# Four consecutive rows of a K or V page to one partition, in the sample attention of a decoder layer

### Which function is being tuned?

```python
past_k = cache_k[l][page_table].reshape(n_dec, n_pages * PAGE_SIZE, FOX_HEADS, FOX_DH)
past_v = cache_v[l][page_table].reshape(n_dec, n_pages * PAGE_SIZE, FOX_HEADS, FOX_DH)
...
kk = jnp.concatenate([pk, k_f], axis=1)
vv = jnp.concatenate([pv, v_f], axis=1)
lf_all = jnp.concatenate([plf.astype(jnp.float32), logf], axis=1)
D = jnp.cumsum(lf_all, axis=1)
...
s = jnp.einsum('bqhd,bkhd->bhqk', qb, k, preferred_element_type=jnp.float32) * scale
s = s + jnp.transpose(dqb, (0, 2, 1))[..., None] - dk_t
mask = k_pos[None, :] <= qpb[:, None]
s = jnp.where(mask, s, -jnp.inf)
p = jax.nn.softmax(s, axis=-1)
return jnp.einsum('bhqk,bkhd->bqhd', p.astype(v.dtype), v)
```

### Which lines change?

A page is seen as 32 groups of four consecutive rows. Each group, 8 KB that are contiguous in the cache, goes to one partition, so a page fills 32 partitions of four tiles, and four pages fill the four tiles of one half. Column `q` of tile `j` is then row `j` of group `q` of that half. The bias is put in the same order when it is split into its two parts, so the two passes of VectorE become six with a strided read. Since a half is only filled by four pages, four pages of the first sequence are loaded early instead of six, and the other four after the end of prompt attention. The number of transfers and their bytes stay.

```diff
--- before.py
+++ after.py
@@ -571,6 +571,21 @@
                 return 1536 + 512 * a, n
             return 1024 * (a % 2) + (0 if n <= 512 else 512 - n // 2), n
 
+        ROWS = 4
+
+        def page_home(dst, t):
+
+            part = P // ROWS
+            at, half = part * (t % ROWS), ROWS * (t // ROWS)
+            return dst[at:at + part, half:half + ROWS, :].rearrange("p a b -> p (a b)")
+
+        def page_rows(src, page):
+            return src[bass.ds(page, 1), :, :].rearrange("a (p j) n -> p (a j n)", j=ROWS)
+
+        def key_order(ap):
+
+            return ap[:, 0:PAST].rearrange("p (h q j) -> p h j q", q=P, j=ROWS)
+
         def by_batch(ap):
 
             return ap.rearrange("p (b l) -> p b l", l=LS)
@@ -618,8 +633,7 @@
                     load(U_HG + i, (U_HG + i) % 2, w_in_v[:, :, off + P * h:off + P * h + P])
 
             def load_page(page, dst, src, landed, t):
-                sp.dma_start(dst[:, t, :], src[bass.ds(page[t], 1), :, :].rearrange("a p n -> p (a n)"))\
-                    .then_inc(landed[t // (NPG // 2)], 16)
+                sp.dma_start(page_home(dst, t), page_rows(src, page[t])).then_inc(landed[t // (NPG // 2)], 16)
 
             def load_pages(page, dst, src, landed, part):
                 for t in range(NPG // 2 * part, NPG // 2 * part + NPG // 2):
@@ -636,7 +650,7 @@
             sp.wait_ge(qk_split, G)
             sp.wait_ge(new_stashed, G)
             sp.wait_ge(tok_copied, 6 * G)
-            for t in range(6):
+            for t in range(ROWS):
                 load_page(page, sK, ck_v, sk_landed, t)
             sp.dma_start(k_sample[0].rearrange("b l h d -> (b l) (h d)"), k_new_tok[:, :]).then_inc(rows_stored, 16)
             sp.dma_start(v_sample[0].rearrange("b l h d -> (b l) (h d)"), v_new[:, :]).then_inc(rows_stored, 16)
@@ -647,7 +661,7 @@
                 .then_inc(rows_stored, 16)
             sp.wait_ge(pv_done, NT * G)
             sp.wait_ge(kv_stored, 32 * G)
-            for t in range(6, NPG):
+            for t in range(ROWS, NPG):
                 load_page(page, sK, ck_v, sk_landed, t)
             page = page_numbers(1)
             for e in order:
@@ -884,8 +898,7 @@
                     if after and t % 4 == 0:
                         pool.wait_ge(spv_half, 2 * b + (t // 4 - 1))
                         past_waits(pool, "pool")
-                    pool.dma_start(sV[:, t, :], cv_v[bass.ds(page[t], 1), :, :].rearrange("a p n -> p (a n)"))\
-                        .then_inc(sv_landed[t // 4], 16)
+                    pool.dma_start(page_home(sV, t), page_rows(cv_v, page[t])).then_inc(sv_landed[t // 4], 16)
 
             value_pages(0)
             with pool.Fori(1, NB) as b:
@@ -1647,9 +1660,15 @@
             phase_end(dve, "dve", 2)
 
 
-            v.tensor_copy(d_two[0:TS, :], d_past)
+            past_of = [d_two[i * TS:i * TS + TS, 0:PAST].rearrange("p (h j q) -> p h j q", j=ROWS, q=P) for i in range(2)]
+            new = slice(PAST, PAST + LS)
+            v.tensor_copy(d_two[0:TS, new], d_past[:, new])
+            for half in range(2):
+                v.tensor_copy(past_of[0][:, half], key_order(d_past)[:, half])
             dve.drain()
-            v.tensor_sub(d_two[TS:2 * TS, :], d_past, d_two[0:TS, :].bitcast(F32))
+            v.tensor_sub(d_two[TS:2 * TS, new], d_past[:, new], d_two[0:TS, new].bitcast(F32))
+            for half in range(2):
+                v.tensor_sub(past_of[1][:, half], key_order(d_past)[:, half], past_of[0][:, half].bitcast(F32))
             dve.wait_ge(pool_zeroed, 3)
 
             def queries(b):
```

### What does the profiler show before the change?

The page is one execution under the profiler, slowest core; times in us unless marked ns, Lnnn a source line. Parts: engine busy times, 40 slices in busy tenths (PEclk is TensorE's granted clock), DMA queues, the critical chain, the costliest instruction groups (busy, mean ns, idle before and its releaser), DMA issues.

```text
span 1921.6 us, 36540 instructions
## 1 busy us (share of the span) xinstructions
PE 1830.4 (95%) x14184; PEld 1652.7 (86%) x14184; DVE 1048.1 (55%) x1719; ACT 783.0 (41%) x1353; POOL 245.9 (13%) x387
## 2 busy tenths in 40 slices
PE   4999999789999999999999999999999999999997
PEld 2778878567898898888888779999999999999996
DVE  4654344553544443412111465777787878595967
ACT  4545445333332332211111334545455554545453
POOL 2221021233110111111110061000000020000001
PEclk9999999899999999999999999999999999999998
DMA  8111012496121122433332743342334363334333
GB/s 292 34 46 46 23 46 73 145 326 222 45 57 46 33 67 68 122 109 110 116 102 67 213 134 99 89 111 80 97 89 109 82 154 91 89 89 110 89 89 94
DMA packets 225687, 197.07 MB, mean 103 GB/s; under 512 B 11929, under 2 KB 198602, under 8 KB 224522
## 3 DMA queue, kind: packets, MB, share of 16 engines
q1 hardware_dynamic: 205776, 138.77, 24.8%
q0 software_dynamic: 16880, 50.61, 9.0%
q10 hardware_dynamic: 2890, 5.73, 0.8%
HBM read 176.01 MB, written 19.06 MB: 102 GB/s over the span
## 4 chain that ended last, share of the span: by engine, by line
PE 86%; DVE 4%; DMA 3%; issue 2%; ACT 2%; POOL 1%; PEld 1%; POOLq 0%; DVEq 0%; ACTq 0%; SPq 0%; PEldq 0%
PE psum L283 25%; PE psum L2600 20%; PE psum L2611 17%; PE psum L2479 5%; PE psum L2527 4%; PE psum L2230 2%; PE psum L2217 2%; PE psum L2291 1%; DMA work<-in_cache_k 1%; PE psum L2297 1%; PE psum L2452 1%; DMA work<-in_cache_v 1%; PE psum L2192 1%; PE psum L2193 1%; DMA mix<-in_x_prompt 1%
## 5 line engine op out<-in xcount | busy, mean ns | idle before, releaser
L2600 PE MATMUL psum<-h_hi,region_r 128*128 128x272 f32 x2048 | 344.1, 288 | 0.0
L2611 PE MATMUL psum<-region_r 128*128 128x272 f32 x2688 | 339.6, 288 | 0.6 <-DVE region_r L1994 0.3
L2611 PEld LDWEIGHTS psum<-region_r 128*128 128x128 f32 x2688 | 337.9, 188 | 1.5 <-DVE region_r L1994 0.6
L1951 DVE TENSOR_TENSOR region_r<-region,region_r 128x512 fp32r<-128x512 f32 x352 | 242.2, 690 | 153.0 <-ACT region_r L1345 150.7
L2600 PEld LDWEIGHTS psum<-h_hi,region_r 128*128 128x128 f32 x2048 | 291.3, 188 | 0.3 <-DVE region_r L1951 0.2
L1345 ACT ACTIVATE region_r<-region 128x512 fp32r<-128x512 f32 x352 | 220.5, 628 | 170.9 <-PE psum L2611 139.7
L283 PE MATMUL psum<-h_hi,w_hi 128*128 128x288 f32 (+1 forms) x1056 | 238.7, 334 | 1.8 <-issue 1.1
L283 PE MATMUL psum<-h_hi,w_lo 128*128 128x288 f32 (+1 forms) x1056 | 233.9, 330 | 0.0
L283 PE MATMUL psum<-h_lo,w_hi 128*128 128x288 f32 (+1 forms) x1056 | 233.8, 330 | 0.0
L2600 PE MATMUL psum<-h_lo,region_r 128*128 128x272 f32 x1024 | 211.9, 288 | 0.0
L283 PEld LDWEIGHTS psum<-h_hi,w_hi 128*128 128x128 f32 x1056 | 159.2, 188 | 26.7 <-issue 11.3
(11 more groups left out here) (390 smaller groups left out, 2525.0 us busy)
## 6 DMA issues: line engine op xcount, KB each, us to landing
region<-in_w_mlp_up SPq DMA_DIRECT2D x64, 512.0 KB, 5.4
region<-in_w_mlp_down SPq DMA_DIRECT2D x64, 512.0 KB, 5.2
w_raw<-in_w_in SPq DMA_DIRECT2D x44, 512.0 KB, 3.9
work<-in_cache_k SPq DMA_DIRECT2D x64, 256.0 KB, 5.8
work<-in_cache_v POOLq DMA_DIRECT2D x64, 256.0 KB, 4.9
work<-in_ada_w POOLq DMA_DIRECT2D x32, 512.0 KB, 4.4
work<-in_ada_w SPq DMA_DIRECT2D x8, 1024.0 KB, 18.1
out<-work POOLq DMA_DIRECT2D x12, 512.0 KB, 4.0
```

Source lines behind the costliest of these rows:

```text
L1951: v.tensor_sub(ring_lo[n % RING], weight_of(n), ring_hi[n % RING].bitcast(F32)).then_inc(mw_lo, 1)
L2600: last = mm(outs[half], w[n % RING][:, k, :], m[:, 4 * part + k, at:at + H], start=(part == 0 and k == 0 and w is ring_hi and m is h_hi), ...
L2611: done = mm(job_bank(FIRST_BANK[q] + i), w[n % RING][:, k, :], m[k][:, at, :], start=(k == 0 and w is ring_hi and m is high), stop=(k == 3 ...
```

### How long did it take before?

| | |
|---|---|
| time, median of 3 | 1922.39 us (1921.6 to 1923.84) |
| the profiled execution | 1923.12 us, span 1921.6 us |
| mean granted TensorE clock | 0.987 |
| TensorE matmul busy | 1830.4 us (95%) |
| VectorE, ScalarE, GpSimd busy | 1048.1, 783.0, 245.9 us |
| HBM read | 176.01 MB |
| loads of K and of V pages | 64 and 64, 256 KB each |

### What did the forecast say?

Transfers were taken to set the pace in sample attention (DMA share 0.98 to 0.99). Slower pages, +16 us, and the bias passes, +1 us, summed to 1939 us as likeliest, range 1913 to 1968.

### Faster or slower?

Slower: a run takes 2.4% more time than it did.

The changed kernel took 1969.66 us (median of 4 runs, 1966.69 to 1972.1) against 1921.99 us before; the ratio estimated from all runs is 1.0241, 95% interval 1.0221 to 1.0261 (the quotient of the two medians is 1.0248). By the medians it is 47.7 us slower.

The account below looks back on a forecast made before the run.

Parts of the forecast that it names:

- A page alone at half rate: Sample attention: a page written to a quarter of the partitions runs at about half of 416, 208 GB/s.
- K beside V at 300 GB/s: Sample attention: K and V transfers, sometimes in different quarters of the partitions, together move an estimated 300 GB/s.
- +16 us: Sample attention: the 33.6 MB take 112 us instead of 96 at 350 GB/s, adding 16 us to the path.
- Runs of 8 KB worth 416 GB/s: Sample attention: at the 416 GB/s of 8 KB rows into all partitions, one batch's 4.19 MB take 10.1 us, not 12.
- the case for faster: Sample attention: quarters overlap freely, long runs give 416 GB/s, TensorE gains 8 of 9.5 us less 1: 1915 us; faster 0.37.
- The passes that split the bias +1 us: Bias split: two passes of 0.72 and 1.23 us become six with strided reads, about +1 us once.
- the pages loaded late little: Two pages moved behind the prompt's end add little, as transfers wait there anyway.

### Why the direction was right and the size was wrong

The main cause: a page that goes to 32 neighbouring partitions is written at a little more than half the rate, and sample attention, which waits for its pages, grew from 103.7 to 149.8 us. There the DMA engines moved 209 to 225 GB/s in the full stretches, at a share of about 1.02, where pages over all 128 partitions had moved 350 to 386 GB/s. With the page spread over every fourth partition instead, all else kept (32 partitions a page, runs of 8 KB) but the order of the bias that fits it, the rate came back to 379 to 382 GB/s in full stretches and the time to 1919.65 us, a ratio to the kernel before of 0.9999 (0.9982 to 1.0015). With runs of 2 KB in the same 32 neighbours it stayed at 209 GB/s and 1970.49 us.

1. A page alone at half rate: right as far as it was measured. The forecast was 208 GB/s, half of the 416 that loads into all partitions reached at the start of the kernel; measured were 209 to 225, with both queues at work (a page alone was not measured). It had been read from one transfer of 256 KB into 64 partitions that took as long as 512 KB into 128. That was thin evidence, but it held: with 64 partitions to a page the rate was 229 GB/s. Some luck is in the figure, for pages over all partitions reach 380 to 386 GB/s in full stretches and not 416, and half of that is 190 to 193. The Trainium skill, "SBUF — State Buffer", section "Door 1", says that neighbours from 0 to 31 and from 0 to 63 reach the same 8 of 16 ports; by its map every fourth partition reaches all 16. The runs agree: 216 and 229 GB/s for neighbours, 354 for every fourth over the same 50 us.

2. K beside V at 300 GB/s, because their transfers would sometimes be in different quarters of the partitions: this step failed, and it is the term that was mis-sized. No row stood behind the 300; measured were 216 GB/s from 400 to 490 us and 210 over the stage. Forecast +16 us and 1939 us in all, with a range to 1968; measured +46.1 us on the stage and 1969.66 us. With 216 in the place of 300 the same sum gives 156 us for the 33.6 MB of all pages instead of 96, which is +60 us and too much. That comes from its base: the 96 us are reckoned at 350 GB/s throughout, but before the change the stage moved 306 GB/s on the mean, at a DMA share of 0.86, and this slack took up part of the loss. So a second, smaller error hid a part of the first.

   No stretch of 10 us in the changed kernel shows a rate above 225 GB/s, except for the first (241 GB/s from 360 to 370 us, at a share of 1.02). With V's pages in the order 2, 3, 0, 1, so that V starts on the other side than K (a side is partitions 0 to 63 or 64 to 127), it was 216 GB/s from 400 to 490 us, as in the changed kernel, and 1968.09 us; with every transfer on the other side than the one before it in its queue, 228 GB/s and 1959.9 us (one run each). The same 16 DMA engines serve both queues: in the changed kernel the packets of K's queue took 53.5% of their time from 400 to 450 us and those of V's 48.9%, so they were busy throughout at half the rate, and the other side's rate did not come on top. Which two pages were in flight together was not followed, and how the two sides are held up inside the DMA engines no run here shows. The Trainium skill, "SBUF — State Buffer", section "Can I just issue two DMAs to hit both halves?", answers no, with 6% gained. The runs agree: nothing gained with V's order changed, 6% with the sides alternating (228 against 216 GB/s). The prediction had looked at which partitions a transfer reaches, and took it without a row that a second queue would use the others.

3. Runs of 8 KB worth 416 GB/s: wrong, though apart from its half in step 1 it carried only the case for faster. Spread over all sides the long runs gave 379 and 382 GB/s in full stretches; the short runs of the kernel before gave 380 and 386. The 416 GB/s were mostly those of transfers of 1 MB each at the start of the kernel, and what lifts them above these was not tried.

4. The passes that split the bias +1 us, and the pages loaded late little: right in effect. The passes took 3.5 us instead of 1.95, and TensorE waited 5.2 us for the four late pages. With the pages spread over every fourth partition it still waited 3.1 us for the same four, behind even more passes, and yet the stage took 104.2 us against 103.7. What took the wait back was not followed.

5. A consequence that was not forecast: waiting 43.3 us for pages instead of 9.5, TensorE was granted a mean clock of 0.80 in the stage instead of 0.95, and its busy time rose by 15.6 us. For the most part that is no second cause: the DMA engines had no slack from 400 to 490 us (share 1.03), so a faster TensorE would have waited longer there, and with the pages spread the clock was 1.00 from 400 to 450 us. They had about 3 us of idle time from 370 to 390 us (shares 0.90 and 0.81), so a few of the 46.1 us may lie with the lower clock; no run separates them.

### What carries over to other kernels?

Before you lay a load out over fewer partitions, ask which sides of the partitions it still reaches: here 32 or 64 neighbours got 209 to 229 GB/s, 32 partitions at a stride of four got 354 over the same stretch. Where a layout must pack several pages into one tile, stride them through the partitions instead of stacking them (four was the only stride tried). And a stage whose DMA share is near 1 pays for every lost GB/s, so ask what the other queues can add before an estimate lets them fill the gap.

### What had not been expected of the hardware

A DMA share of 1.02 does not mean full rate: it stood beside 216 GB/s in the changed kernel and beside 380 GB/s before, for loads of the same pages. And transfers that change between the two halves of the partitions gained 6% (228 against 216 GB/s from 400 to 490 us) and not the double; with only V's order changed against K's they gained nothing.
